# Prompt attention's chunk mask: a depth-one TensorE product in place of a VectorE memset

## The diff under test

The score product no longer ends its sum in the bank; a second product of depth one (one row of `CMP` against 64 ones) adds -1e30 or 0 to the last 64 columns and ends it. VectorE's memset goes, and with it its link to the reduction. Beside -1e30 a score vanishes in the addition.

```diff
                 for c in range(2):
-                    q = mm(PS[:, 2 * (n % 2) + c, 0:P * (t + 1)], DQT[half(c), h, t * P:(t + 1) * P], DKT[half(c), h, 0:P * (t + 1)])
+                    mm(PS[:, 2 * (n % 2) + c, 0:P * (t + 1)], DQT[half(c), h, t * P:(t + 1) * P], DKT[half(c), h, 0:P * (t + 1)], True, False)
+                    q = mm(PS[:, 2 * (n % 2) + c, P * (t + 1) - 64:P * (t + 1)], CON[64:65, CMP:CMP + P], CON[64:65, CONE:CONE + 64], False, True)
                 q.then_inc(p_scores, 1)
...
                 ps = PS[:, 2 * (n % 2):2 * (n % 2) + 2, 0:nk]
-
-                link(dve.memset(ps[0:64, :, nk - 64:nk], BIG))
                 if n >= 2:
                     dve.wait_ge(p_exp, 2 * (n - 1))
```

## What the kernel has to compute

```python
def one_block(args):                      # a block of 128 queries, 4 blocks
    qb, blk = args
    q_chunk = (blk * Q_BLOCK + jnp.arange(Q_BLOCK)) // CHUNK
    s = jnp.einsum('bqhcd,bkhcd->bhcqk', qb, k).astype(jnp.float32) * scale
    visible = key_chunk[None, :] <= q_chunk[:, None]
    s = jnp.where(visible, s, -jnp.inf)
    return jnp.einsum('bhqk,bkhd->bqhd', diff_weights(s, lam), vf)
```

## Where the time went without the edit

| | us |
|---|---|
| time, median of 3 runs (lowest to highest) | 1325.92 (1322.65 to 1329.92) |
| profiled execution: time | 1324.41 |
| profiled execution: span of its trace | 1322.6 |
| TensorE busy in the span (PE) | 1267.2 |
| weight loads of TensorE (PEld) | 1118.9 |
| VectorE busy (DVE) | 805.0 |
| ScalarE busy (ACT) | 581.7 |
| chain of waits that ended last: share of TensorE | 90% |
| mean granted TensorE clock | 0.985 |

### Its profile

One profiled execution on the slowest core, in us unless ns is written; L12 is line 12 of the kernel. 1 busy time (PEld: TensorE's weight loads), 2 busy tenths in 40 slices (PEclk: granted clock), 3 DMA queues, 4 the chain that ended last, 5 costly groups with the idle time before them and its releaser, 6 DMA issues.

```text
span 1322.6 us, 22950 instructions
## 1 busy us (share of the span) xinstructions
PE 1267.2 (96%) x8000; PEld 1118.9 (85%) x8000; DVE 805.0 (61%) x1460; ACT 581.7 (44%) x1145; POOL 315.3 (24%) x276
## 2 busy tenths in 40 slices
PE   4999999999999999999999888979999999999997
PEld 2899999999888878988877466869999999988886
DVE  3877676676644766352417865379776676654484
ACT  4634343433334656422214574365444444433463
POOL 0633433434200000001010513027344444310000
PEclk9999999999999999999998899989999999999999
DMA  9654544545247761322221424232322322134563
GB/s 314 207 160 146 160 150 146 159 151 163 99 155 273 264 213 47 128 89 71 88 92 39 135 87 143 64 112 65 93 82 79 95 79 79 62 113 159 202 217 138
DMA packets 167154, 175.85 MB, mean 133 GB/s; under 512 B 10378, under 2 KB 139922, under 8 KB 167099
## 3 DMA queue, kind: packets, MB, share of 16 engines
q1 hardware_dynamic: 165754, 171.31, 40.8%
q0 software_dynamic: 1344, 3.81, 0.9%
HBM read 165.79 MB, written 9.05 MB: 132 GB/s over the span
## 4 chain that ended last, share of the span: by engine, by line
PE 90%; DVE 4%; ACT 2%; DMA 2%; issue 1%; SPq 0%; DVEq 0%; ACTq 0%
PE ps L1274 86%; DMA w_raw_start<-in_w_ada 2%; DVE h_sums_lo L2001 1%; DVE w_lo L2001 1%; DMA k_cache<-in_cache_k 0%; PE ps L1869 0%; ACT x_norm L960 0%; PE ps L1565 0%; DVE resid L2237 0%; PE ps L1303 0%; DVE h_b_lo L2001 0%; PE ps L1620 0%; PE ps L1835 0%; PE ps L1334 0%; DVE modulated_pairs L2102 0%
## 5 line engine op out<-in xcount | busy, mean ns | idle before, releaser
L1274 PE MATMUL ps<-h_sums_hi,w_sums_hi 128*128 128x320 f32 x1216 | 375.8, 313 | 1.4 <-DVE h_b_lo L2001 1.4
L1274 PE MATMUL ps<-h_sums_lo,w_sums_hi 128*128 128x320 f32 x1216 | 370.6, 309 | 0.0
L1274 PE MATMUL ps<-h_sums_hi,w_sums_lo 128*128 128x320 f32 x1216 | 370.5, 309 | 0.0
L2001 DVE TENSOR_TENSOR w_lo<-w_raw,w_hi 128x1024 fp32r<-128x1024 f32 (+2 forms) x106 | 145.6, 1374 | 198.7 <-ACT w_hi L924 124.0
L1274 PEld LDWEIGHTS ps<-h_sums_hi,w_sums_hi 128*128 128x128 f32 x1216 | 227.0, 188 | 11.9 <-issue 11.3
L1274 PEld LDWEIGHTS ps<-h_sums_lo,w_sums_hi 128*128 128x128 f32 x1216 | 227.2, 188 | 0.0
L1274 PEld LDWEIGHTS ps<-h_sums_hi,w_sums_lo 128*128 128x128 f32 x1216 | 227.0, 188 | 0.0
L864 ACT ACTIVATE silu_gate<-silu_gate 128x320 f32<-128x320 f32 x80 | 37.9, 474 | 287.6 <-DVE silu_gate L2133 287.6
L924 ACT ACTIVATE w_hi<-w_raw 128x1024 fp32r<-128x1024 f32 x88 | 93.3, 1060 | 142.4 <-PE ps L1274 128.7
L2001 DVE TENSOR_TENSOR w_sums_lo<-w_raw,w_sums_hi 128x512 fp32r<-128x512 f32 x132 | 111.1, 846 | 43.0 <-ACT w_sums_hi L860 42.2
L1274 PE MATMUL ps<-w_hi,h_t_hi 128*128 128x512 f32 (+2 forms) x360 | 135.3, 376 | 1.1 <-DVE w_lo L2001 1.1
(11 more groups left out here) (346 smaller groups left out, 1787.9 us busy)
## 6 DMA issues: line engine op xcount, KB each, us to landing
w_raw<-in_w_ffn_out SPq DMA_DIRECT2D x88, 512.0 KB, 3.7
w_raw<-in_w_ffn_in SPq DMA_DIRECT2D x86, 512.0 KB, 3.9
w_raw<-in_w_ada SPq DMA_DIRECT2D x22, 1024.0 KB, 5.0
w_raw<-in_w_in SPq DMA_DIRECT2D x10, 1024.0 KB, 5.1
w_raw_start<-in_w_ada SPq DMA_DIRECT2D x8, 1024.0 KB, 8.3
w_raw_late<-in_w_ada SPq DMA_DIRECT2D x6, 1024.0 KB, 7.5
w_raw<-in_w_out SPq DMA_DIRECT2D x4, 1024.0 KB, 5.0
k_cache<-in_cache_k SPq DMA_DIRECT2D x8, 512.0 KB, 4.8
```

What stands on the lines that cost most here:

```text
L1274: return pe.matmul(out, lhsT, rhs, start=start, stop=stop)
L2001: return dve.tensor_tensor(dst, raw, hi.bitcast(F32), ALU.subtract)
```

## A guess before measuring

No engine was taken to bound all of the prompt's attention: TensorE and VectorE fill different stretches. Added products +3.9 us, memset -1.4 us, sum +2.5 us: 1328.5 us forecast, between 1323 and 1334 us.

## Measured

The edit cost 3.8% of the run time.

The change made the kernel slower: 1378.25 us at the median of four runs against 1325.22 us, a ratio of 1.038 with a 95% interval of 1.035 to 1.040. The ratio is taken from three of the four runs, of 1372.45 to 1378.47 us; the fourth took 5865.76 us at a mean granted clock of 0.205 and is left out of it.

The account below looks back on a forecast made before the run.

Parts of the forecast that it names:

- What the change removes: Prompt's attention, VectorE: one memset less per turn, 0.2 us each, at most 3.2 us over 16 turns; 1.4 us taken off.
- What the change adds: Prompt's attention, TensorE: four 64-column instructions per turn, 0.3 us at full clock, 0.55 us at half; +3.9 us in sum.
- The half clock: Prompt's attention, TensorE: about five turns run at half clock and pay 0.55 us each for the added products, +2.7 us.
- the strongest way to the other side: Added products keep TensorE busier ahead of 741 us, the half-clock stretch of some 10 us shrinks or goes; near 1322 us.
- That the delay reaches the end: Behind the prompt's attention the chain of waits is on TensorE too, so the +2.5 us should reach the kernel's end.

## Looking back

### Why the prediction was wrong

The main cause: the mask product has one row, the score products around it 64, and in the change it parts the two halves' score products, which had run side by side on the two halves of TensorE's rows. One at a time they leave half of the rows idle, and in that state the granted clock stayed at 0.50 (1.2 of 2.4 GHz) from about 746 to 831 us, where it had been 0.50 for 10 us. With the mask product given 64 rows, those of its own half, and nothing changed in number or order, the kernel took 1325.26 us, 0.9994 of before; with one row it took 1378.25 us.

**What the change removes** didn't matter. The prediction took 1.4 us off for VectorE's memset; with the memset out and no mask product in, the kernel measured 0.9997 of before (0.998 to 1.001), which can't tell a gain of 1.4 us from none.

**What the change adds** was too small by more than half. The prediction gave a turn's four added records 0.3 us at full clock and 0.55 us at half; they take 0.72 us (2 x 0.36) and 1.22 us (2 x 0.61). It drew a line through score records of 128 and 512 columns and read 64 columns off it, as if any neighbour would do. A pair of mask products of 64 rows took 0.27 us, close to the forecast, because the two ran side by side. Two of one row run one behind the other and took 0.59 us with no score product between them; with the score products between them, as in the change, they took 0.72 us, so some 0.13 us come with the further changes of depth. The Trainium skill, "TensorEngine Tiling (Array Packing)", section Key Properties, says that changing the tiling mode drains TensorE. The trace agrees with it, by these 0.72 against 0.59 us, if a product of another depth counts as a change of mode.

**The step that failed** is the one not written down: that the score products stay as they were. The four score records were read as a chain, 0.42 ns per column and record, while in truth two of them ran at a time. Two records of 0.79 us that together take 0.80 us were in the trace before. With the pair parted, one half's score product of 256 columns takes the 1.22 us at half clock that both had taken together.

**The half clock** was taken to cost about five turns, and the strongest way to the other side was that more products would shorten it. It went the other way. TensorE was busy for all of a stretch of 64 us at 0.50, so being busy did not bring the clock back. The runs tell the reasons apart: score products one at a time on 64 rows, with no mask product at all, took 1355.78 us with the clock at 0.50 from 748 to 796 us; one at a time on all 128 rows they took 1324.70 us with the clock at 1.00 from 748 us on. Half-empty rows alone thus cost 28 us (1355.78 against 1327.64 us for the kernel before on the same chip). The other 25 or so of the 53 us come with the mask products and the changes of depth; how they split was not measured.

How much of it is the clock can be estimated. The half clock lasts about 85 us after and 10 before. If TensorE set the pace all through and its times halved at full clock, (85 - 10) / 2 = 37 of the 50 us by which the attention grew are the clock's, and at least some 13 are products that stand one behind the other. The 37 us are an upper bound, since a mask product goes from 0.61 to 0.36 us and not to half, and VectorE and ScalarE would have ended more of the waits at full clock.

**That the delay reaches the end**, since the chain of waits stays on TensorE behind the attention, was right: the attention grew by 50.3 us and the span by 53.6.

**The order of the products**, the first rival reason tried, is not the cause in itself. With the mask products of one row behind both score products, the kernel took 1336.86 us, 41 us less, since the pair runs together again. With mask products of 64 rows in that order it took 1324.61 us, so the one-row products themselves account for the last 12 us; with them the half clock lasted about 34 us, with 64 rows about 10. But with 64 rows the order of the change cost nothing either (1325.26 us): the engine took the second half's score product ahead of the first half's mask product.

### What to carry to other kernels

Products on half of TensorE's rows were cheap here because a neighbour ran in the other half, so before putting anything between them look whether their records overlap, and give what you add the same depth, on the rows of its own half. Padding the depth-one products to 64 rows with rows that add nothing cost nothing here and saved 53 us. Whether a one-row product on its own half's rows would do was not run. Price an added TensorE instruction also by what it does to the clock: a stage that falls to half clock pays for every product in it, not only for the new one.

### What the runs showed of the hardware

- Products of 64 rows on different halves were not run in program order: with score, mask, score, mask in the program, the trace has all four score records ahead of the first mask record (756.24 and 756.99 us). The Trainium skill, "TensorEngine Tiling (Array Packing)", section Key Properties, says that different tiles can run weight loads and products in parallel. The trace agrees: the two halves' first score records start 13 ns apart.
- TensorE busy for 16.00 of 16 us in stretch after stretch stayed at a granted clock of 0.50 while its score products used 64 of 128 rows one at a time (1355.78 us); with the same number of products on all rows the clock was 1.00 from 748 us on (1324.70 us). With 128 rows the longer score products (1.29 against 0.84 us in a turn of 384 columns) cost nothing that shows in the time.
- With mask products of 128 rows between the score products the clock stayed at 0.50 about as long as with those of one row (1371.75 and 1378.25 us): the few rows of the added product are not the main cause. They are not without a price either: behind both score products, mask products of one row took 1336.86 us and those of 64 rows 1324.61 us.
